# Six RMS norms split into two halves of 128 tokens, with the matmuls next to them split the same way

## The edit

Six norms (before ffn0, ffn1, ffn3, ffn4, gmlp and ffn5) are computed for tokens 0 to 127 first and then for tokens 128 to 255. The last slot in front of each norm runs all its products for the early half, then all for the late half, whose results go to separate places in the ACC banks already read and are added to `x` by eight extra half-wide operations. The sums of squares of the early half stand between the late products. The two slots behind the norm run their products for the early half, with the late sums of squares among them, then for the late half. The same 128x128 weight tiles are loaded for either half. VectorE's and ScalarE's operations on the norm are split too, and the low part of one weight slot is made during the additions in place of after them. Apart from this, in the attention units that have a bias, the division by the sum and the gate becomes one two-scalar operation per head, and the bias and the extreme value become one operation per head.

```diff
+FAR = 3e38
+LOWS = (2, 6)
...
+LATE = {"ffn0": "ffn0_late", "ffn1": "ffn1_late", "ffn3": "ffn3_late", "ffn4": "ffn4_late", "gmlp": "gmlp_late", "ffn5": "ffn5_late"}
...
+    def late_sum_of(self, m):
+        return self.ACC[:, m // 4, (m % 4) * P:(m % 4 + 1) * P]
...
+    def early_square(norm, k):
+        te.wait_ge(s.squared, 8 * NORM[norm] + k + 1)
+        last = mm(m.WRK[:, 3, 0:P], ones, m.squares[:, k, 0:P], k == 0, k == DK - 1)
+        if k == DK - 1:
+            last.then_inc(s.summed, 1)
+    def late_square(norm, k):
+        te.wait_ge(s.squared, 8 * NORM[LATE[norm]] + k + 1)
+        last = mm(m.WRK[:, 3, P:S], ones, m.squares[:, k, P:S], k == 0, k == DK - 1)
+        if k == DK - 1:
+            last.then_inc(s.summed, 1)
+    def first_two_by_halves(tile, slots, parts):
+        for n in slots:
+            te.wait_ge(s.split, n + 1)
+        for half in range(2):
+            for k in range(DK):
+                if half:
+                    te.wait_ge(s.xlow, 8 * PARTS[LATE[parts]] + k + 1)
+                else:
+                    te.wait_ge(s.xlow, 8 * PARTS[parts] + k + 1)
+                for j in range(2):
+                    for b in range(2):
+                        last = tile(j, b, k, half == 0 and k == 0 and b == 0, slice(half * P, (half + 1) * P))
+                    if half and k == DK - 1:
+                        last.then_inc(s.used, 1)
+                if half == 0 and 2 <= k <= 5:
+                    late_square(parts, 2 * k - 4)
+                    late_square(parts, 2 * k - 3)
...
         together = parts and not release and together
-        if together:
+        if together and parts in LATE:
+            first_two_by_halves(tile, slots[0:2], parts)
+            for u in range(2):
+                beside_slot(u)
...
+    def last_down_by_halves(n, source, norm, sums):
+        for c in range(DK):
+            for kk in range(2):
+                high, low = source(kk)
+                last = mm3(m.sum_of(c)[:, 0:P], n, kk * DK + c, high[:, 0:P], low[:, 0:P], False, True, skip_group_check=True)
+            if c % 2 and c < DK - 1:
+                last.then_inc(s.sums, 1)
+            elif c == DK - 1:
+                last.then_inc(s.sums, 3)
+        for c in range(DK):
+            if c % 4 == 0:
+                te.wait_ge(s.added, 8 * SUMS[sums] + c // 2 + 2)
+            for kk in range(2):
+                high, low = source(kk)
+                last = mm3(m.late_sum_of(c), n, kk * DK + c, high[:, P:S], low[:, P:S], kk == 0, kk == 1)
+            if c == DK - 1:
+                last.then_inc(s.used, 1)
+            elif c == 0:
+                early_square(norm, 0)
+                early_square(norm, 1)
+                early_square(norm, 2)
+            elif c < 6:
+                early_square(norm, c + 2)
...
-        first_two()
+        if parts in LATE:
+            first_two_by_halves(up_tile, [up_slot(name, j) for j in range(2)], parts)
+        else:
...
     def rms_norm(norm, source, ready, shift=None):
-        squares(source, ready)
-        root_of_sums(norm, m.RINV)
-        high_parts(norm, shift)
+        early, late = slice(0, P), slice(P, S)
+        def late_squares(k):
+            ac.wait_ge(s.added, ready[1] + 8 + k + 1)
+            ac.activation(m.squares[:, k, late], source[:, k, late], ACT.Square).then_inc(s.squared, 1)
+        def high(k, tok):
+            if shift is None:
+                copy(m.XH[:, k, tok], m.H[:, k, tok]).then_inc(s.xhigh, 1)
+            else:
+                ac.activation(m.XH[:, k, tok], m.H[:, k, tok], ACT.Identity, bias=shift[:, k:k + 1]).then_inc(s.xhigh, 1)
+        for k in range(DK):
+            ac.wait_ge(ready[0], ready[1] + k + 1)
+            ac.activation(m.squares[:, k, early], source[:, k, early], ACT.Square).then_inc(s.squared, 1)
+        ac.wait_ge(s.summed, NORM[norm] + 1)
+        inverse_root(m.RINV[:, early], m.WRK[:, 3, early], 1.0 / D, s.rooted)
+        for k in range(DK):
+            ac.wait_ge(s.normed, 8 * NORM[norm] + k + 1)
+            high(k, early)
+            if 1 <= k <= 4:
+                late_squares(2 * k - 2)
+                late_squares(2 * k - 1)
+        ac.wait_ge(s.summed, NORM[LATE[norm]] + 1)
+        inverse_root(m.RINV[:, late], m.WRK[:, 3, late], 1.0 / D, s.rooted)
+        for k in range(DK):
+            ac.wait_ge(s.normed, 8 * NORM[LATE[norm]] + k + 1)
+            high(k, late)
...
+    def norm_by_halves(norm, source, gain, sums, gate=None, shift=None):
+        early, late = slice(0, P), slice(P, S)
+        def scaled(k, tok):
+            ve.scalar_tensor_tensor(m.H[:, k, tok], source[:, k, tok], gain[:, k:k + 1], m.RINV[:, tok], ALU.mult, ALU.mult
+                                    ).then_inc(s.normed, 1)
+        def low(k, tok, at):
+            ve.wait_ge(s.xhigh, 8 * PARTS[at] + k + 1)
+            ve.scalar_tensor_tensor(m.XL[:, k, tok], m.H[:, k, tok], 0.0 if shift is None else shift[:, k:k + 1],
+                                    m.XH[:, k, tok].bitcast(F32), ALU.add, ALU.subtract).then_inc(s.xlow, 1)
+        def add_late(c):
+            dst = source[:, c, late]
+            if gate is None:
+                ve.tensor_tensor(dst, m.late_sum_of(c), dst, ALU.add).then_inc(s.added, 1)
+            else:
+                ve.scalar_tensor_tensor(dst, m.late_sum_of(c), gate[:, c:c + 1], dst, ALU.mult, ALU.add
+                                        ).then_inc(s.added, 1)
+        ve.wait_ge(s.rooted, NORM[norm] + 1)
+        for k in range(DK):
+            scaled(k, early)
+            if k:
+                low(k - 1, early, norm)
+            if k == 1:
+                ve.wait_ge(s.used, sums + 1)
+            if 1 <= k <= 4:
+                add_late(2 * k - 2)
+                add_late(2 * k - 1)
+        low(DK - 1, early, norm)
+        ve.wait_ge(s.rooted, NORM[LATE[norm]] + 1)
+        for k in range(DK):
+            scaled(k, late)
+            if k:
+                low(k - 1, late, LATE[norm])
+        low(DK - 1, late, LATE[norm])
...
-    def add_sums(name, dst, gate=None):
+    def add_sums(name, dst, gate=None, lows=(), late=False):
         base = 3 * SUMS[name]
         for c in range(DK):
+            if c in lows:
+                low_half()
             if c % 2 == 0 and c < DK - 2:
                 ve.wait_ge(s.sums, base + c // 2 + 1)
+            elif c == DK - 2 and late:
+                ve.wait_ge(s.sums, base + 6)
             elif c == DK - 2:
                 ve.wait_ge(s.used, SLOTS[name][-1] + 1)
             if gate is None:
...
-        if unit.gate is not None:
-            ve.tensor_tensor(unit.total, unit.total, unit.gate, ALU.mult).then_inc(*own.up())
-            ve.wait_ge(*own.now())
-        ve.tensor_tensor(unit.prob, unit.prob, over_cols(unit.total, unit.keys), ALU.mult).then_inc(s.shared, 1)
+        for h in range(unit.count):
+            part = unit.prob[:, h, :]
+            last = ve.tensor_scalar(part, part, unit.total[:, h:h + 1], unit.gate[:, h:h + 1], ALU.mult, ALU.mult)
...
-            ve.scalar_tensor_tensor(u.prob, u.view, -1.0, u.bias, ALU.mult, ALU.subtract).then_inc(*own.up())
-            ve.wait_ge(*own.now())
-            ve.tensor_reduce(u.max, u.prob, AX_X, ALU.min).then_inc(s.maxed, 1)
+            for h in range(u.count):
+                last = ve.tensor_tensor_reduce(u.prob[:, h, :], u.view[:, h, :], u.bias[:, h, :], -1.0, FAR, ALU.add, ALU.min,
+                                               u.max[:, h:h + 1])
+            last.then_inc(s.maxed, 1)
...
-    add_sums("out0", m.X)
-    rms_norm("ffn0", m.H, m.X, m.v("norm_ffn", 0, DK))
+    add_sums("out0", m.X, None, LOWS, True)
+    norm_by_halves("ffn0", m.X, m.v("norm_ffn", 0, DK), SLOTS["out0"][-1])
...
     gate = half_gate(1, 0, "c")
-    modulated("ffn4", m.X, 1, 0, "c")
-    feed_forward("ffn4")
-    add_sums("ffn4", m.X, gate)
-    modulated("gmlp", m.X, 1, 1, "c")
+    gain = input_gain(1, 1, "c")
+    add_sums("ffn4", m.X, gate, LOWS, True)
+    norm_by_halves("gmlp", m.X, gain, SLOTS["ffn4"][-1], gate, m.shift(1, 3, "c"))
...
```

More of the change, by code:

```diff
@@ L68, in numbered @@
     return {name: n for n, name in enumerate(names.split())}
-NORM = numbered("mem0 mix0 ffn0 mem1 mix1 ffn1 ctx final x2 hc attn ffn3 ffn4 gmlp ffn5")
+NORM = numbered("mem0 mix0 ffn0 ffn0_late mem1 mix1 ffn1 ffn1_late ctx final x2 hc attn ffn3 ffn3_late ffn4 ffn4_late "
+                "gmlp gmlp_late ffn5 ffn5_late")
 PAIRED = numbered("mix0 mem1 mix1 ctx final x2 hc attn")
-PARTS = numbered("mem0 mix0 ffn0 mem1 mix1 ffn1 ctx x2 hc attn ffn3 ffn4 gmlp ffn5")
-SUMS = numbered("out0 ffn0 out1 ffn1 ffn2c ffn2 out_a ffn3 ffn4 out_c ffn5")
+PARTS = numbered("mem0 mix0 ffn0 ffn0_late mem1 mix1 ffn1 ffn1_late ctx x2 hc attn ffn3 ffn3_late ffn4 ffn4_late "
+                 "gmlp gmlp_late ffn5 ffn5_late")
+SUMS = numbered("out0 out0_late ffn0 out1 out1_late ffn1 ffn2c ffn2 out_a out_a_late ffn3 ffn3_late ffn4 ffn4_late "
+                "out_c out_c_late ffn5")
```

(72 more changed lines are left out.)

## The program it belongs to

```python
def rms_norm(x, w):
    xf = x.astype(jnp.float32)
    y = xf * lax.rsqrt(jnp.mean(xf * xf, axis=-1, keepdims=True) + EPS)
    return (y * w.astype(jnp.float32)).astype(x.dtype)

def conv_glu(h, w_up, conv_w, conv_b, w_down):
    gate, val = jnp.split(h @ w_up, 2, axis=-1)
    gate = causal_dwconv(gate, conv_w) + conv_b
    return (jax.nn.silu(gate) * val) @ w_down
...
        x = x + jnp.concatenate([mix, mo], axis=-1) @ w_out[i]
        x = x + conv_glu(rms_norm(x, norm_ffn_w[i]), ffn_w_up[i], ffn_conv_w[i], ffn_conv_b[i], ffn_w_down[i])
```

## Where the time went without the edit

| | |
|---|---|
| median time | 2110.24 us (2106.53 to 2110.3) |
| profiled execution's own time | 2110.25 us |
| its span | 2108.9 us |
| mean granted TensorE clock | 0.985 |
| PE busy | 2045.2 us (97%), 16508 matmuls |
| PEld busy (weight loads) | 1993.0 us (95%), 16508 loads |
| DVE busy | 1435.3 us (68%) |
| ACT busy | 1042.0 us (49%) |
| chain that ended last, by engine | PE 87%, DVE 9%, ACT 2%, DMA 1%, issue 1% |

### Profiler output for the unedited kernel

The page is one execution under the profiler, slowest core; times in us unless marked ns, Lnnn a source line. Parts: engine busy times, 40 slices in busy tenths (PEclk is TensorE's granted clock), DMA queues, the critical chain, the costliest instruction groups (busy, mean ns, idle before and its releaser), DMA issues.

```text
span 2108.9 us, 38227 instructions
## 1 busy us (share of the span) xinstructions
PE 2045.2 (97%) x16508; PEld 1993.0 (95%) x16508; DVE 1435.3 (68%) x2157; ACT 1042.0 (49%) x1626; POOL 148.7 (7%) x230
## 2 busy tenths in 40 slices
PE   8999999999998999999999999889999999999999
PEld 7999899999997999999999998669999999999999
DVE  5697558886745698887787778746667555655554
ACT  5554455455644544564454446544445444554443
POOL 0005001110000011101101110300000000000000
PEclk9999999999999999999999999999999999999999
DMA  6331158884522488868877884224664444333443
GB/s 248 148 153 61 50 206 304 305 295 170 206 114 81 193 316 310 302 226 305 305 270 285 304 308 174 108 114 188 256 260 172 180 184 186 158 146 147 183 187 131
DMA packets 74387, 434.39 MB, mean 206 GB/s; under 512 B 8419, under 2 KB 8435, under 8 KB 34156
## 3 DMA queue, kind: packets, MB, share of 16 engines
q1 hardware_dynamic: 46460, 329.69, 40.8%
q0 software_dynamic: 27472, 100.69, 13.4%
q10 hardware_dynamic: 288, 1.57, 0.2%
HBM read 430.86 MB, written 1.06 MB: 205 GB/s over the span
## 4 chain that ended last, share of the span: by engine, by line
PE 87%; DVE 9%; ACT 2%; DMA 1%; issue 1%; SPq 0%; ACTq 0%; DVEq 0%
PE WRK L524 58%; PE ACC L524 28%; DVE low L1909 3%; DMA raw<-in_weights 1%; DVE AR L1931 1%; DVE PROJ L2072 1%; ACT high L1276 1%; DVE XL L1926 0%; DVE MRING L1979 0%; ACT AR L1775 0%; DVE X L1965 0%; DVE SIDE L2177 0%; ACT AR L1678 0%; DVE tiny L2357 0%; DVE AR L2175 0%
## 5 line engine op out<-in xcount | busy, mean ns | idle before, releaser
L524 PE MATMUL WRK<-XH,high 128*128 128x256 f32 x3312 | 953.2, 288 | 29.4 <-DVE XL L1926 28.7
L524 PE MATMUL WRK<-XL,high 128*128 128x256 f32 x3312 | 943.5, 285 | 0.0
L524 PE MATMUL WRK<-XH,low 128*128 128x256 f32 x3312 | 943.2, 285 | 0.0
L1909 DVE TENSOR_TENSOR low<-raw,high 128x1024 fp32r<-128x1024 f32 x618 | 732.3, 1227 | 281.1 <-ACT high L1276 280.5
L1276 ACT ACTIVATE high<-raw 128x1024 fp32r<-128x1024 f32 x618 | 617.6, 1048 | 259.1 <-DMA raw<-in_weights 160.6
L524 PEld LDWEIGHTS WRK<-XH,high 128*128 128x128 f32 x3312 | 642.3, 194 | 38.9 <-issue 27.8
L524 PEld LDWEIGHTS WRK<-XL,high 128*128 128x128 f32 x3312 | 642.7, 194 | 1.5 <-issue 1.2
L524 PEld LDWEIGHTS WRK<-XH,low 128*128 128x128 f32 x3312 | 642.1, 194 | 0.0
L524 PE MATMUL ACC<-HIDH,high 128*128 128x256 f32 x1232 | 351.0, 285 | 1.1 <-DVE HIDL L1993 1.1
L524 PE MATMUL ACC<-HIDH,low 128*128 128x256 f32 x1232 | 348.6, 283 | 0.0
L524 PE MATMUL ACC<-HIDL,high 128*128 128x256 f32 x1232 | 348.6, 283 | 0.0
(11 more groups left out here) (313 smaller groups left out, 1721.2 us busy)
## 6 DMA issues: line engine op xcount, KB each, us to landing
raw<-in_weights SPq DMA_DIRECT2D x309, 1024.0 KB, 4.9
MRING<-in_wmod POOLq DMA_DIRECT2D x184, 512.0 KB, 4.9
cst<-in_cst SPq DMA_DIRECT2D x1, 1536.0 KB, 17.6
PROJ<-bias_line POOLq DMA_DIRECT2D x1, 1536.0 KB, 8.1
SIDE<-in_mem SPq DMA_DIRECT2D x4, 256.0 KB, 3.9
X<-in_x SPq DMA_DIRECT2D x1, 1024.0 KB, 12.4
SIDE<-in_mem POOLq DMA_DIRECT2D x1, 1024.0 KB, 5.3
SIDE<-in_ctx ACTq DMA_DIRECT2D x1, 1024.0 KB, 8.2
```

The source lines that it names most:

```text
L524: return te.matmul(out, lhsT, rhs, start=start, stop=stop, **kw)
L1909: last = ve.tensor_tensor(m.low[:, n % RAW, cols], m.raw[:, n % RAW, cols], m.high[:, n % HIGH, cols].bitcast(F32), ALU.subtract)
```

## On the chip

New time over old: 1.0577, so slower.

The changed kernel takes 2230.36 us (median of four runs, 2218.45 to 2239.64) against 2109.98 us; the ratio is 1.0577, 95% interval 1.055 to 1.0604. The direction was the one forecast, the size about double: 120 us in place of 62.

What follows compares the result with a forecast made beforehand. TensorE, busy 97% of the span, was taken to bound the kernel: 2110 us plus 90 for extra matmuls with their weight loads, minus 28 for shorter waits, slow matmuls and attention, gave 2172 us, between 2154 and 2194 in 8 of 10.

Steps and rivals of the forecast that it cites:

- The pace of a halved matmul: Around the six norms, a 128-token matmul is paced by its 128x128 weight load, about 0.113 us, saving nearly nothing per matmul.
- The rival for a faster kernel: Full tiles with 128 tokens reach 0.061 us each, halves cost nothing, kernel ends at about 2084 us; chance of faster 0.12.
- The gain: Work removed around six norms, 6 x 4.4 or about 26 us, plus perhaps 2 us from joined attention operations.
- the waits: At each of six norms, TensorE's 3.0 us wait for XL and small waits for squares mostly covered; some 19 us.
- the attention operations: Joined operations in the attention units, expected to give perhaps 2 us more.
- a dozen slow matmuls a norm: After each norm's wait, about a dozen matmuls 0.21 us apart against a mean of 0.124, about 1.2 us, would go.
- the loads: 144 extra matmuls a norm, each loading a 128x128 tile: 15 us more a norm, 90 us over six norms.
- the sum's treatment of the clock: Slow matmuls after each norm's wait counted as about 1.2 us gained; no clock cost entered for the halved stretches.

## Looking back

### Why the change made the kernel slower, and the prediction too small

**The main cause.** Halving the tokens of 144 matmuls a norm doubles the number of full 128x128 weight loads, and this costs twice over: about 80 us of TensorE time at full clock, of which the shorter waits give back about 14, and about 63 us of clock, because the halved matmuls behind a fall of the clock left it at half for 44 to 58 us at a time (73 us lost in three such stretches, 10 us less elsewhere).

**The pace of a halved matmul was right.** The prediction read 0.112 us for a one-column matmul against a full tile, and 0.113 from the lengths of loads, and put that pace on the halved ones. They start 0.111 us apart at full clock in the changed kernel. With only the last slots halved, the time at full clock rose by 27 us; with only the first two slots halved, by 53 us: 80 us, where the prediction had 90. The Trainium skill, "TensorE: Matmul & The Clock Gate", section "LDWEIGHTS (loading the stationary operand)", gives the load as its columns divided by 1.2, in ns, whatever the rows: 107 ns for 128 columns and 53 for 64. At full clock the trace agrees for 128 columns, with 0.111 us from start to start. The 0.06 us of 64 columns do not test it, since tiles of 30 columns ran at 0.061 us too. And at half clock the starts with 128 columns were 0.213 us apart, twice what the page gives.

**The rival for a faster kernel was wrong for a reason that is now shown.** It took 0.061 us a matmul from a place with 128 moving columns and 30 stationary ones. That pace is real, but it belongs to the narrow tile: the first two slots halved with 64 stationary columns in place of 128 ran at 0.06 us a matmul and took 2108.74 us, the time of the kernel before, and with 128 columns they took 2282.61 us.

**The gain was smaller than 28 us, about 14.** The loads add 80 us at full clock and the whole change only 66. The prediction's 28 us had three parts: some 19 for the waits, 2 for the attention operations, and 7 for a dozen slow matmuls a norm. The waits came out as forecast: those for the norm's low parts went from 28.7 to 14.7 us and those for squares from 5.9 to 0.6, with 0.7 us of new ones, 19 us in all. The joined attention operations are worth 4 to 5 us (2105.18 us alone, ratio 0.9978), 2 to 3 of them at full clock. The 7 us that were to come from a clock that falls less did not come. So waits and attention give some 21 us at full clock, and 14 arrive: the change costs about 7 us beside the loads, and no run shows where. The whole forecast at full clock was 90 - 21 = 69 us and the measurement 66: the loads were 10 us too dear and the gain 7 us too large, which nearly cancelled by luck.

**The step that failed is the sum's treatment of the clock.** The prediction counted the clock once, as a gain of 7 us: about a dozen slow matmuls after each wait that the change would remove. It put what the clock costs in the halved stretches at nothing, without a reason, and measured were 63 us more of clock lost. This is the whole miss: 70 us on the clock, less 3 at full clock, is 67, and the profiled run was 9 us slower than the median, which leaves the 58 us between 2172 and 2230. In the kernel before the clock is back 3.4 to 6.8 us after it fell, because 256-token matmuls follow. Behind the norms of the changed kernel 192 halved ones follow, and at half clock they are 0.213 us apart and the clock stays there until they are over: 58 us before ffn3, where it fell already in the last slot in front of the norm, and 44.4 us each before ffn4 and gmlp. Half of that is lost, 73 us in the profiled run. That the change shortens the wait does not help enough: 0.81 us of idle before ffn4 and before gmlp was followed by a fall, about 2 us after TensorE had restarted. The same 0.81 us before ffn5 was not, nor were 0.66 us before ffn0 and ffn1, so the length of the gap alone does not decide it. Nor is it the same from run to run: the timed runs of the changed kernel lie in two pairs: granted clock 0.957 and 0.958 with 2239.5 us, 0.967 with 2218 to 2221 us, a difference of about one such stretch.

Experiments bear this out. With the waits whole and only the first two slots halved, all six norms had a stretch of 41 to 44 us at half clock, and the kernel took 2282.61 us, more than with the whole change. With the gaps of the changed kernel filled by useless matmuls the three long stretches were gone and it took 2177.09 us instead of 2230.36. With half-wide tiles behind the same waits no stretch exceeded 6.8 us. So neither halved matmuls alone nor a gap alone does it, but a fall with full-tile, 128-token matmuls behind it. The same pair turned up at a place nobody had in mind: with only the last slots halved, the one with a wait of 2.7 us in its middle had 17.1 us at half clock.

TensorE's busy share shows none of this. It was 44.16 of 44.40 us in a stretch where the clock stayed at half. The Trainium skill, same page, section "Part 1: The HAM clock gate (the "warmup" mystery)", says that the throttled state is the default and that activity releases it, and its table names the full-clock state busy. By the busy time of the profile that does not hold here; what the gate counts as activity these runs do not show, only that full tiles with 128 moving tokens at half clock did not release it, and that half-wide tiles with the same tokens did.

Left open: where the 7 us at full clock go, what decides whether a short gap is followed by a fall, and which property of a full tile with 128 tokens keeps the clock at half.

### What to carry to other kernels

Before splitting the moving side of a matmul, compare its streaming time with the load of its stationary tile: below the balance a half costs as much as a whole, and here 256 tokens were just above it (0.12 against 0.11 us). Look at what follows a wait, too: full tiles with 128 moving tokens left the clock at half for as long as they lasted (41 to 58 us), so put full-length matmuls behind a gap, or close the gap. Read the granted clock beside every busy share, since a busy TensorE may be at half speed for tens of microseconds.

### What the runs showed of the hardware

- Three-product float32 matmuls against a 128-column tile start 0.111 us apart with 128 moving tokens and 0.12 us apart with 256 at full clock; with 64 stationary columns and 128 tokens, 0.06 us.
- At half clock the first are 0.213 us apart, and the granted clock stayed at half for 41 to 58 us with TensorE busy over 90% of that time. With 256-token matmuls behind the wait, or half-wide tiles, no stretch was over 6.8 us.
- In the changed kernel the clock fell 1.8 and 2.4 us after TensorE had restarted from idle gaps of 0.81 us, and not at all after a third gap of that length.
- A full float32 matmul of 128x128 by 256 tokens (as used for the squares and fillers) takes about 0.43 us, more than three of the split ones at 0.12.
